# A decoder trunk on one core: the first layer's up-projections in the 512-column form, and one weight piece in four split by GpSimd

## The chip, the cores and the metric

The kernel runs on one core of a Trainium2 chip. A core has TensorE (PE in the profile, its weight loads PEld), VectorE (DVE), ScalarE (ACT), GpSimd (POOL) and SyncE (SP, which here only issues the weight loads). The metric is the device time of one execution in microseconds (us).

## The reference

One sequence of 256 tokens of width 2048 passes two layers, each a token mixer and a gated convolutional feed-forward network, every one behind a modulated RMS norm. Layer 0's mixer is a dilated attention of 16 heads, layer 1's a state-space layer.

```python
cs = silu(c)
for i in range(DEPTH):                     # DEPTH = 2
    mod = (cs @ ada_w[i] + ada_b[i])       # six parts of 2048: shift, scale, gate, twice
    sh1, sc1, g1, sh2, sc2, g2 = split(mod, 6)
    h = rms_norm(x, norm1_g[i]) * (1 + sc1) + sh1
    mix = dilated_attention(h, ...) if i == 0 else s5_mixer(h, ...)
    x = x + g1 * mix
    h = rms_norm(x, norm2_g[i]) * (1 + sc2) + sh2
    x = x + g2 * conv_ffn(h, ...)
return rms_norm(x, final_norm_g)

def conv_ffn(h, w_up, conv_w, conv_b, w_down):     # w_up: 2048 x 11264, w_down: 5632 x 2048
    a = h @ w_up
    a = conv_b + conv_w[0]*a[t-2] + conv_w[1]*a[t-1] + conv_w[2]*a[t]
    gate, up = split(a, 2)
    return (silu(gate) * up) @ w_down
```

All of it is float32.

## The kernel before

**Products in three terms.** Activations lie transposed in SBUF: 128 channels on the partitions, 256 tokens along the free dimension. Every float32 operand of a large matmul is split into a high part in the matmul's own format (fp32r) and a low part that holds the rest; a product is high x high + high x low + low x high.

**Streams and pieces.** Each weight matrix is a `Stream` of blocks of 128 output channels. A block consists of pieces: 8 (in the down-projections 8, 7 and 7) squares of 128x128, one DMA of 512 KB, number `j` in its pass, `i` the pass of a loop. For each piece SP loads `raw[j % ring]` (8 buffers, in the head passes 7), ACT copies it to `w_hi[j % LAG]` (L589), DVE subtracts to get `w_lo[j % LAG]` (L1145) and counts `lo_ready`, and PE multiplies. `LAG` is 4: ACT starts on piece j when PE has finished piece j - 4 (`piece_done`). SP loads a piece when the count `lo_ready` says that its buffer's last user has been split.

**Two forms on PE.** The narrow form has three matmuls of 256 columns a square (L1876 to L1878). The wide form, for streams in `WIDE`, has one of 512 columns (the high weights against the high and low activations side by side, L1871) and one of 256 (L1874, at a block's end L1870), into the two halves of one PSUM bank; the halves must be added afterwards. Layer 1's up-projections are wide, layer 0's narrow. In the up-projections blocks come in pairs (gate and up), 4 pieces a pair. In the wide form ACT copies a block's second half out of PSUM (L834, `tail`) and DVE adds the first (L1507, `join_halves`), which frees the bank (`block_out`); then ACT makes the third tap (L846), DVE the other two (L1521, L1524) and, once a pair, the gated product (L1533), ACT its high part (L863) and GpSimd its low part (L1773). In the narrow form the taps read PSUM and there is no tail and no join.

**Order.** Each engine's order is written out: `run_steps` calls the step of piece j and then whatever is `late` at j, so an engine stands at each wait in turn. In a wide pair that begins at piece 4p, ACT has a tail at 4p+4 and 4p+6 and a tap at 4p+5 and 4p+7; DVE has a join at 4p+4 and 4p+6 and two taps at 4p+5 and 4p+7. The low part of the gated product is at 4p+9 on GpSimd.

**Modulation.** The modulation vectors of later parts are computed beside the streams: SP loads pieces of `ada_w` (512 KB) and DVE adds each, scaled, into `acc` (L1051, the first of sixteen L1048). The first layer's up-projections carry 124 of them (`up0a` 3 passes of 24 pieces with 16 each, `up0a_end` 16 pieces with 12, `up0b` 3 of 24 with 16, `up0b_end` 16 with 16). The first head pass, `qkv0` (28 pieces, narrow), carries 32 (L1061, L1064), in its first 21 pieces.

**GpSimd before and in `qkv0`** makes factors of tables (L1681 to L1718), the first half before and at the start of `qkv0`, the second when the norm of all 16 tiles is there (`norm_lo`). Behind the attention output it sums squares for the norm (L1659, L1661). **The norm** then runs on DVE: mean (L1078), reciprocal (L1081), three short Newton instructions (L1083, L1085, L1088), then the tiles. Four pieces of the next stream are split ahead of a norm (`split_first`).

Of the kernel before, what the change touches and what calls it, by code (L numbers as in the profile page):

```python
# [23 lines left out]
F32 = mybir.dt.float32  # L24
# [6 lines left out]
P = 128  # L31
# [17 lines left out]
LAG = 4  # L49
# [7 lines left out]
ADA = 4  # L57
WIDE = {"qkv", "ssm_out", "up1a", "up1a_end", "down1a", "up1b", "up1b_end",
        "down1b"}
CHUNK = 4  # L60
NCH = T // CHUNK


class Stream:


    def __init__(self, name, base, blocks_before, slots, uses, count, pieces, ring, tight, ada, sum_due, take_due,
                 crossed):
        self.base, self.block0, self.count, self.pieces = base, blocks_before, count, pieces
        self.own_part = ada is not None and name != "down0a"  # L70
        self.name, self.ring, self.tight, self.slots, self.ada = name, ring, tight, slots, ada
        self.wide = name in WIDE
        self.length = len(pieces)
        self.sum_due, self.take_due = sum_due or self.length - 3, take_due or self.length + 1
        self.blocks = pieces[-1][0] + 1
        self.crossed = crossed
        self.uses = list(uses)
        assert self.length % ring == 0 and self.length % LAG == 0 and base % LAG == 0
        assert self.blocks % 2 == 0 and blocks_before % 2 == 0
        self.end_of = [max(j for j, p in enumerate(pieces) if p[0] == (b | 1 if b < crossed else b))  # L80
                       for b in range(self.blocks)]
# [6 lines left out]
    def number(self, i, j):  # L88

        return self.base + i * self.length + j  # L90

    def block(self, i, b):
# [109 lines left out]
def build(nc, a, out):  # L202
    st = plan()
    ctx = ExitStack()
    with ctx:
# [6 lines left out]
        def sem(name):  # L212
            return ctx.enter_context(nc.semaphore(name))
# [164 lines left out]
        ada_in = [sem(f"ada_in{s}") for s in range(ADA)]  # L378
        hi_ready, lo_ready, piece_done, block_out = sem("hi_ready"), sem("lo_ready"), sem("piece_done"), sem("block_out")
        cs_ready = sem("cs_ready")  # L380
        ada_summed, ada_used = sem("ada_summed"), sem("ada_used")
# [48 lines left out]
        def tails_before(name):  # L430

            n = 0
            for s in st.values():
                if s.name == name:
                    return n
                if s.wide and not s.name.startswith(("up", "qkv")):
                    n += s.count * s.blocks

        def ada_part_done(name):
# [37 lines left out]
        def _(sp):  # L477
# [31 lines left out]
            def weights(name, src, done=0):  # L509
                s = st[name]  # L510

                def load(i, j):
# [5 lines left out]
                    ahead = s.tight if isinstance(i, int) and i == 0 and j < s.ring else s.ring  # L518
                    wait(sp, lo_ready, n - ahead + 1)
                    sp.dma_start(raw[:, j % s.ring, 0:nk * P], src(i, blk)[:, k0 * P:(k0 + nk) * P]).then_inc(  # L520
# [48 lines left out]
        def _(act):  # L569
# [347 lines left out]
            act.wait_ge(mod_ready, 20)  # L917
            act.wait_ge(lo_ready, st["ssm_in"].base)
            load_bp(0)
# [96 lines left out]
        def _(dve):  # L1016
# [124 lines left out]
            def low(s):  # L1141
                def f(i, j):
                    _, _, nk, _ = s.pieces[j]
                    dve.wait_ge(hi_ready, s.number(i, j) + 1)
                    V.tensor_tensor(w_lo[:, j % LAG, 0:nk * P], raw[:, j % s.ring, 0:nk * P],  # L1145
                                    w_hi[:, j % LAG, 0:nk * P].bitcast(F32), ALU.subtract).then_inc(lo_ready, 1)
                    if s.ada:
# [501 lines left out]
        def _(pool):  # L1649
            G = nc.gpsimd  # L1650
            def square_step(k, number):

# [45 lines left out]
            for re, im in ((e_re, e_im), (ef[:, 2, :, 0, :], ef[:, 3, :, 0, :])):  # L1698
                if re is not e_re:
                    pool.wait_ge(norm_lo, KT)  # L1700
                link(G.memset(re[:, :, 0:1], 1.0))
# [38 lines left out]
            for hl in range(2):  # L1740
                late.setdefault(14 * hl + 14 + 11, []).append(mix(2, hl))
            run_steps(pool, s.count, s.length, lambda i, j: None, late)

            def residual(name, norm_number, carry=None, keep=False):
# [13 lines left out]
                if norm_number:  # L1758
                    for b in range(s.blocks):
                        late.setdefault(s.end_of[b] + 4, []).append(sq(b))  # L1760
                return run_steps(pool, s.count, s.length, lambda i, j: None, late, carry=carry, keep=keep)

            def up(name, carry):
# [12 lines left out]
                for pl in range(s.blocks // 2):  # L1776
                    late.setdefault(4 * pl + 9, []).append(low_act(pl))
                return run_steps(pool, s.count, s.length, lambda i, j: None, late, carry=carry, keep=True)

# [31 lines left out]
            for n in range(KT):  # L1811
                late.setdefault(2 * n + 4, []).append(magnitudes(n))
                late.setdefault(2 * n + 13, []).append(g_low(n))
            carry = run_steps(pool, s.count, s.length, lambda i, j: None, late, keep=True)

# [18 lines left out]
            for b in range(s.blocks):  # L1834
                late.setdefault(s.end_of[b] + 3, []).append(whole(b))
                late.setdefault(s.end_of[b] + 6, []).append(gate_low(b))
            carry = run_steps(pool, s.count, s.length, lambda i, j: None, late, carry=sooner(carry, 2), keep=True)
            residual("ssm_out", 3, carry)
# [6 lines left out]
        def _(pe):  # L1845
            mm = nc.tensor.matmul

            def products(s, hi, lo, ready, cross=False):


                def piece(i, j, signals, cut_at=None, rest=False):
# [4 lines left out]
                    if k0 == 0 or held:  # L1856
                        wait(pe, block_out, s.block(i, b) - (1, 2, 2, 3, 2, 1)[min(b, 5) if s.crossed else 0])
                    pe.wait_ge(lo_ready, n + 1)
                    o = home(s, b)
# [347 lines left out]
```

## Time and profile before

| | |
|---|---|
| time, median of 3 runs | 2781.56 us (2776.03 to 2781.61) |
| profiled execution, its own time | 2784.36 us |
| its span in the profile | 2782.6 us |
| granted TensorE clock, mean | 0.987 |
| PE, DVE, ACT, POOL busy | 97%, 81%, 45%, 17% |
| `qkv0` | about 60 to 150 us |
| up-projections of layer 0 | about 880 to 1117 us and 1242 to 1495 us |

Busy time is the union of an engine's instructions. A duration runs to the instruction's end, and the next one can start some 0.1 us before that, so what an instruction costs its engine is read from start to start. An instruction's duration includes what it waits for once it has been started.

### The profile page before, as it was taken

To read this page: it belongs to the slowest core of one execution; us is meant where nothing else is said; L and a number is where in the kernel's file an instruction comes from. 1 tells how busy PE (TensorE), PEld (TensorE's weight loads), DVE (VectorE), ACT (ScalarE), POOL (GpSimd) and SP (SyncE) were. 2 spreads that over 40 slices of the span, in tenths; PEclk is the share of its full clock that TensorE was granted. 3 is DMA by queue.
4 is the path that set the end of the run, shared out by engine and by line. 5 is a ranking of instruction groups with operands and counts; after the bars stand their busy time and mean duration, and the time that the engine had idled before them with its cause. 6 is when DMAs were issued, how large, how long until landed. Compare 5 with 4: busy or idle time off the path is not lost.

```text
span 2782.6 us, 55517 instructions
## 1 busy us (share of the span) xinstructions
PE 2705.5 (97%) x21388; PEld 2479.7 (89%) x21388; DVE 2260.8 (81%) x3001; ACT 1263.1 (45%) x1775; POOL 480.9 (17%) x461
## 2 busy tenths in 40 slices
PE   5998999999999999999999999999999999999998
PEld 1898888888899999999999999999788888888887
DVE  6997887777789988889989788998898875677755
ACT  2443444444434444434444344444365553455542
POOL 4162101101132000000011111244301100011122
PEclk8999999999999999999999999999999999999999
DMA  9999978778765888878988967778767766655563
GB/s 374 392 336 344 314 269 279 266 268 265 248 224 201 328 301 292 295 233 315 332 300 287 291 211 241 234 256 323 265 229 239 258 182 185 193 186 184 183 184 110
DMA packets 241846, 724.67 MB, mean 260 GB/s; under 512 B 51056, under 2 KB 60016, under 8 KB 240880
## 3 DMA queue, kind: packets, MB, share of 16 engines
q1 hardware_dynamic: 185184, 666.98, 70.0%
q10 hardware_dynamic: 56464, 54.95, 6.4%
q8 instruction: 136, 2.23, 0.3%
q14 instruction: 62, 0.51, 0.1%
HBM read 700.60 MB, written 25.43 MB: 261 GB/s over the span
## 4 chain that ended last, share of the span: by engine, by line
PE 88%; DVE 2%; POOL 1%; ACT 0%; issue 0%; DMA 0%; DVEq 0%; ACTq 0%; POOLq 0%
PE proj L1871 30%; PE proj L1874 14%; PE proj L1876 13%; PE proj L1877 12%; PE proj L1878 12%; PE proj L1870 1%; PE ps L2082 1%; PE ps L1992 1%; PE pmisc L1901 0%; PE pturn L2109 0%; PE ps L2109 0%; PE ps L1990 0%; PE pturn L2114 0%; PE ps L2114 0%; POOL work L1728 0%
## 5 line engine op out<-in xcount | busy, mean ns | idle before, releaser
L589 ACT ACTIVATE w_hi<-raw 128x1024 fp32r<-128x1024 f32 (+1 forms) x896 | 934.2, 1043 | 1077.6 <-PE proj L1878 422.9
L1145 DVE TENSOR_TENSOR w_lo<-raw,w_hi 128x1024 fp32r<-128x1024 f32 (+1 forms) x896 | 1110.2, 1241 | 353.8 <-ACT w_hi L589 350.9
L1871 PE MATMUL proj<-h_hl,w_hi 128*128 128x512 f32 x3008 | 1058.4, 399 | 2.8 <-DVE h_hl L1099 1.9
L1874 PE MATMUL proj<-h_hl,w_lo 128*128 128x256 f32 x2820 | 791.8, 281 | 0.0
L1871 PEld LDWEIGHTS proj<-h_hl,w_hi 128*128 128x128 f32 x3008 | 555.9, 188 | 124.8 <-issue 2.2
L1876 PE MATMUL proj<-h_hl,w_hi 128*128 128x256 f32 x2112 | 609.2, 288 | 20.1 <-DVE work L1321 7.5
L1877 PE MATMUL proj<-h_hl,w_hi 128*128 128x256 f32 x2112 | 600.7, 284 | 0.0
L1878 PE MATMUL proj<-h_hl,w_lo 128*128 128x256 f32 x2112 | 600.2, 284 | 0.0
L1874 PEld LDWEIGHTS proj<-h_hl,w_lo 128*128 128x128 f32 x2820 | 533.6, 189 | 7.1
L1876 PEld LDWEIGHTS proj<-h_hl,w_hi 128*128 128x128 f32 x2112 | 407.6, 193 | 27.7 <-issue 9.8
L1877 PEld LDWEIGHTS proj<-h_hl,w_hi 128*128 128x128 f32 x2112 | 408.7, 194 | 0.0
L1878 PEld LDWEIGHTS proj<-h_hl,w_lo 128*128 128x128 f32 x2112 | 408.4, 193 | 0.0
L1051 DVE SCALAR_TENSOR_TENSOR acc<-ada,cs,acc 128x1024 f32<-128x1024 f32 x285 | 390.1, 1369 | 0.1
L1876 PE MATMUL proj<-a_hl,w_hi 128*128 128x256 f32 x1216 | 345.4, 284 | 0.6 <-DVE a_hl L1365 0.6
L1877 PE MATMUL proj<-a_hl,w_hi 128*128 128x256 f32 x1216 | 344.1, 283 | 0.0
L1878 PE MATMUL proj<-a_hl,w_lo 128*128 128x256 f32 x1216 | 344.0, 283 | 0.0
L1773 POOL TENSOR_TENSOR a_hl<-work,a_hl 128x256 fp32r<-128x256 f32 (+1 forms) x88 | 110.0, 1250 | 1186.3 <-ACT a_hl L863 1186.3
L1871 PE MATMUL proj<-a_hl,w_hi 128*128 128x512 f32 x704 | 246.6, 399 | 0.0
L1876 PEld LDWEIGHTS proj<-a_hl,w_hi 128*128 128x128 f32 x1216 | 233.3, 192 | 1.4 <-DVE a_hl L1365 0.8
L1877 PEld LDWEIGHTS proj<-a_hl,w_hi 128*128 128x128 f32 x1216 | 233.4, 192 | 0.0
L1878 PEld LDWEIGHTS proj<-a_hl,w_lo 128*128 128x128 f32 x1216 | 233.4, 192 | 0.0
L1874 PE MATMUL proj<-a_hl,w_lo 128*128 128x256 f32 x672 | 188.7, 281 | 0.0
(261 smaller groups left out, 2359.4 us busy)
## 6 DMA issues: line engine op xcount, KB each, us to landing
ada<-in_ada_w SPq DMA_DIRECT2D x352, 512.0 KB, 5.9
raw<-in_w_up SPq DMA_DIRECT2D x352, 512.0 KB, 5.3
raw<-in_w_in SPq DMA_DIRECT2D x224, 512.0 KB, 6.0
raw<-in_w_down SPq DMA_DIRECT2D x128, 448.0 KB, 3.6
raw<-in_w_down SPq DMA_DIRECT2D x64, 512.0 KB, 3.8
raw<-in_w_out SPq DMA_DIRECT2D x32, 512.0 KB, 4.6
raw<-in_ssm_w_in SPq DMA_DIRECT2D x32, 512.0 KB, 4.9
raw<-in_ssm_w_gate SPq DMA_DIRECT2D x32, 512.0 KB, 5.5
```

The costliest lines, as they stand in the source:

```text
L589: nc.scalar.activation(w_hi[:, j % LAG, 0:nk * P], raw[:, j % s.ring, 0:nk * P], ACT.Copy).then_inc(hi_ready, 1)
L1051: V.scalar_tensor_tensor(out=v, in0=ada[:, slot, :], scalar=c, in1=v, op0=ALU.mult, op1=ALU.add).then_inc(ada_used, 1)
L1145: V.tensor_tensor(w_lo[:, j % LAG, 0:nk * P], raw[:, j % s.ring, 0:nk * P], w_hi[:, j % LAG, 0:nk * P].bitcast(F32), ALU.subtract).then_in ...
L1773: G.tensor_tensor(a_lo[:, dst, :], gated[:, pl % 2, :], a_hi[:, dst, :].bitcast(F32), ALU.subtract).then_inc(act_lo, 1)
L1870: mm(o, w_lo[:, j % LAG, w], hi[:, k, :], start=False, stop=False)
L1871: ins = mm(both, w_hi[:, j % LAG, w], hl[:, k].rearrange("p c t -> p (c t)"), start=(k == 0), stop=end)
L1874: ins = mm(o, w_lo[:, j % LAG, w], hi[:, k, :], start=False, stop=False)
L1876: mm(o, w_hi[:, j % LAG, w], hi[:, k, :], start=(k == (k0 if held else 0) and not rides), stop=False)
L1877: mm(o, w_hi[:, j % LAG, w], lo[:, k, :], start=False, stop=False)
L1878: ins = mm(o, w_lo[:, j % LAG, w], hi[:, k, :], start=False, stop=end and not carries)
L1992: ins = mm(ps1[:, g * T:(g + 1) * T], qk[:, hl, g, P:T], qk[:, hl, NG + g, :], start=True, stop=True)
L2082: ins = mm(e_ps[n % 2][rows, r, q, :], bp[rows, n % 2, q, r, :], u_rows[rows, n % 2, q, :], start=True, stop=True)
```

## The change

Layer 0's up-projections join `WIDE`. A table `SHARED` names streams in which the low part of every fourth piece, from piece 3 (in `qkv0` from 7), is made by GpSimd, with the same subtraction and a semaphore `lo_pool` of its own. In `qkv0` that is 6 pieces, in the up-projections of layer 0 it is 44. Those who waited for a count of `lo_ready` (SP before it overwrites a buffer, PE before a piece, ACT before it uses the upper buffers for other data) now wait for the low part of the one piece.

```diff
-WIDE = {"qkv", "ssm_out", "up1a", "up1a_end", "down1a", "up1b", "up1b_end",
+WIDE = {"up0a", "up0a_end", "up0b", "up0b_end", "qkv", "ssm_out", "up1a", "up1a_end", "down1a", "up1b", "up1b_end",
         "down1b"}
+SHARED = {"qkv0": 7, "up0a": 3, "up0a_end": 3, "up0b": 3, "up0b_end": 3}
...
+        self.pool_js = [j for j in range(SHARED.get(name, self.length), self.length, LAG)]
...
+        def low_done(eng, s, i, j, back=0):
+
+            if s.on_pool(j):
+                each = len(s.pool_js)
+                eng.wait_ge(lo_pool, i * each + (pool_before(s, j) + 1 - back * each))
+            else:
+                each = s.length - len(s.pool_js)
+                eng.wait_ge(lo_ready, i * each + (s.number(0, j) - pool_before(s, j) + 1 - back * each))
+
+        def place_free(eng, s, i, j, ahead):
+
+            if j >= ahead:
+                low_done(eng, s, i, j - ahead)
+            elif not (isinstance(i, int) and i == 0):
+                low_done(eng, s, i, j - ahead + s.length, 1)
+            elif s.base + j >= ahead:
+                m = s.base + j - ahead
+                before = [v for v in st.values() if v.base <= m][-1]
+                low_done(eng, before, *divmod(m - before.base, before.length))
...
-                    wait(sp, lo_ready, n - ahead + 1)
+                    place_free(sp, s, i, j, ahead)
...
-                    dve.wait_ge(hi_ready, s.number(i, j) + 1)
-                    V.tensor_tensor(w_lo[:, j % LAG, 0:nk * P], raw[:, j % s.ring, 0:nk * P],
-                                    w_hi[:, j % LAG, 0:nk * P].bitcast(F32), ALU.subtract).then_inc(lo_ready, 1)
+                    if not s.on_pool(j):
+                        dve.wait_ge(hi_ready, s.number(i, j) + 1)
+                        V.tensor_tensor(w_lo[:, j % LAG, 0:nk * P], raw[:, j % s.ring, 0:nk * P],
+                                        w_hi[:, j % LAG, 0:nk * P].bitcast(F32), ALU.subtract).then_inc(lo_ready, 1)
...
+            def fourth_low(s):
+                def f(i, j):
+                    if s.on_pool(j):
+                        nk = s.pieces[j][2]
+                        pool.wait_ge(hi_ready, s.number(i, j) + 1)
+                        G.tensor_tensor(w_lo[:, j % LAG, 0:nk * P], raw[:, j % s.ring, 0:nk * P],
+                                        w_hi[:, j % LAG, 0:nk * P].bitcast(F32), ALU.subtract).then_inc(lo_pool, 1)
+                return f
...
                 if re is not e_re:
+                    for j in range(st["qkv0"].length):
+                        fourth_low(st["qkv0"])(0, j)
                     pool.wait_ge(norm_lo, KT)
...
-                return run_steps(pool, s.count, s.length, lambda i, j: None, late, carry=carry, keep=True)
+                return run_steps(pool, s.count, s.length, fourth_low(s), late, carry=carry, keep=True)
...
-                    pe.wait_ge(lo_ready, n + 1)
+                    low_done(pe, s, i, j)
```

## Rows read from the trace of the kernel before

**Rows 1.** The page, part 1: busy time, share of the span and instructions.

```profile
PE 2705.5 (97%) x21388; PEld 2479.7 (89%) x21388; DVE 2260.8 (81%) x3001; ACT 1263.1 (45%) x1775; POOL 480.9 (17%) x461
```

**Rows 2.** The page, part 4: shares of the chain that ended last.

```profile
PE 88%; DVE 2%; POOL 1%; ACT 0%; issue 0%; DMA 0%; DVEq 0%; ACTq 0%; POOLq 0%
```

**Rows 3.** Windows: stretch, its length, busy us and instructions by engine, clock, DMA share, GB/s.

```profile
80.00:130.00 50.00, 47.85 (x444) 46.34 (x444) 49.06 (x43) 20.66 (x32) 0.00 (x0) 1.00 1.03 408
130.00:150.00 20.00, 20.00 (x226) 19.85 (x225) 14.28 (x21) 9.75 (x16) 0.00 (x0) 1.00 0.84 298
882.00:1117.00 235.00, 235.00 (x2112) 234.20 (x2112) 210.22 (x258) 119.88 (x169) 20.29 (x19) 0.99 0.79 283
1120.00:1240.00 120.00, 120.00 (x1059) 119.85 (x1059) 104.46 (x238) 47.83 (x54) 2.90 (x3) 1.00 0.81 260
1242.00:1495.00 253.00, 253.00 (x2282) 252.51 (x2281) 228.58 (x304) 121.93 (x165) 22.02 (x18) 1.00 0.85 304
```

**Rows 4.** Timeline of ScalarE in a narrow up-projection: start, duration, instruction [idle before].

```profile
1002.72 1.06 ACT L589 ACTIVATE w_hi<-raw 128x1024 fp32r<-128x1024 f32 x1 [0.91 <-PE proj L1878]
...
1014.24 1.06 ACT L589 ACTIVATE w_hi<-raw 128x1024 fp32r<-128x1024 f32 x1 [0.91 <-PE proj L1878]
```

**Rows 5.** Timeline of VectorE in a wide up-projection of layer 1.

```profile
2061.02 1.23 DVE L1145 TENSOR_TENSOR w_lo<-raw,w_hi 128x1024 fp32r<-128x1024 f32 x1 [0.39 <-ACT w_hi L589]
2062.16 0.96 DVE L1521 SCALAR_TENSOR_TENSOR work<-work 128x255 f32<-128x255 f32 x1
...
2064.77 1.28 DVE L1051 SCALAR_TENSOR_TENSOR acc<-ada,cs,acc 128x1024 f32<-128x1024 f32 x1
2065.96 0.42 DVE L1507 TENSOR_TENSOR work<-proj,work 128x256 f32<-128x256 f32 x1
...
2067.82 0.48 DVE L1521 SCALAR_TENSOR_TENSOR work<-work 128x255 f32<-128x255 f32 x1
...
2077.27 0.42 DVE L1507 TENSOR_TENSOR work<-proj,work 128x256 f32<-128x256 f32 x1
```

**Rows 6.** Timeline of GpSimd from 43 to 51 us.

```profile
45.64 1.93 POOL L1693 TENSOR_TENSOR before<-before 128x1024 f32<-128x1024 f32 x1
47.65 2.37 POOL L1694 TENSOR_TENSOR before<-before,raw 128x1024 f32<-128x1024 f32 x1
```

**Rows 7.** Timeline of VectorE from 46 to 51 us.

```profile
46.70 0.17 DVE L1081 RECIPROCAL rstd<-root 128x2 f32<-128x2 f32 x1 [0.27 <-ACT root L607]
...
47.81 2.22 DVE L1088 SCALAR_TENSOR_TENSOR rstd<-newton,rstd 128x2 f32<-128x2 f32 x1
```

**Rows 8.** Timeline of GpSimd in a wide up-projection of layer 1.

```profile
2050.07 0.74 POOL L1773 TENSOR_TENSOR a_hl<-work,a_hl 128x256 fp32r<-128x256 f32 x1 [8.52 <-ACT a_hl L863]
2061.37 1.47 POOL L1773 TENSOR_TENSOR a_hl<-work,a_hl 128x256 fp32r<-128x256 f32 x1 [10.57 <-ACT a_hl L863]
```

**Rows 9.** Timeline of VectorE in the second head pass, beside GpSimd's table work.

```profile
184.82 0.41 DVE L1321 TENSOR_TENSOR work<-proj,work 128x256 f32<-128x256 f32 x1
185.16 1.33 DVE L1145 TENSOR_TENSOR w_lo<-raw,w_hi 128x1024 fp32r<-128x1024 f32 x1
186.41 1.76 DVE L1051 SCALAR_TENSOR_TENSOR acc<-ada,cs,acc 128x1024 f32<-128x1024 f32 x1
```

**Rows 10.** Timeline of GpSimd: its last in the first head pass; its last square.

```profile
77.90 1.18 POOL L1685 TENSOR_TENSOR before<-before 128x64 f32<-128x64 f32 x1
...
873.70 0.72 POOL L1661 TENSOR_TENSOR sumsq<-sumsq,square 128x256 f32<-128x256 f32 x1
```

**Rows 11.** Timeline of VectorE at the norm ahead of the first up-projection.

```profile
874.79 1.23 DVE L1145 TENSOR_TENSOR w_lo<-raw,w_hi 128x1024 fp32r<-128x1024 f32 x1
...
876.64 0.16 DVE L1083 TENSOR_TENSOR newton<-rstd 128x2 f32<-128x2 f32 x1
...
877.04 0.16 DVE L1088 SCALAR_TENSOR_TENSOR rstd<-newton,rstd 128x2 f32<-128x2 f32 x1
```

**Rows 12.** The page, part 6: issues, KB each, median us from issue to landing.

```profile
raw<-in_w_up SPq DMA_DIRECT2D x352, 512.0 KB, 5.3
```

More of the change, by code:

```diff
@@ L90, in number, with on_pool @@
         return self.base + i * self.length + j
+    def on_pool(self, j):
+        return j in self.pool_js
     def block(self, i, b):
@@ L379, in build @@
         hi_ready, lo_ready, piece_done, block_out = sem("hi_ready"), sem("lo_ready"), sem("piece_done"), sem("block_out")
+        lo_pool = sem("lo_pool")
         cs_ready = sem("cs_ready")
@@ L437, in tails_before, with pool_before @@
                     n += s.count * s.blocks
+        def pool_before(s, j):
+            n = sum(v.count * len(v.pool_js) for v in st.values() if v.base < s.base)
+            return n + sum(v < j for v in s.pool_js)
+        def low_done(eng, s, i, j, back=0):
[14 more added lines that the diff above has]
+                low_done(eng, before, *divmod(m - before.base, before.length))
         def ada_part_done(name):
@@ L917, in _ @@
             act.wait_ge(mod_ready, 20)
-            act.wait_ge(lo_ready, st["ssm_in"].base)
+            low_done(act, st["down0b"], 0, 46)
+            low_done(act, st["down0b"], 0, 47)
             load_bp(0)
@@ L1741, in _ @@
                 late.setdefault(14 * hl + 14 + 11, []).append(mix(2, hl))
-            run_steps(pool, s.count, s.length, lambda i, j: None, late)
+            run_steps(pool, s.count, s.length, fourth_low(s), late)
             def residual(name, norm_number, carry=None, keep=False):
@@ L1760, in residual @@
                         late.setdefault(s.end_of[b] + 4, []).append(sq(b))
-                return run_steps(pool, s.count, s.length, lambda i, j: None, late, carry=carry, keep=keep)
+                return run_steps(pool, s.count, s.length, fourth_low(s), late, carry=carry, keep=keep)
             def up(name, carry):
@@ L1813, in _ @@
                 late.setdefault(2 * n + 13, []).append(g_low(n))
-            carry = run_steps(pool, s.count, s.length, lambda i, j: None, late, keep=True)
+            carry = run_steps(pool, s.count, s.length, fourth_low(s), late, keep=True)
             s = st["gate"]
@@ L1836, in _ @@
                 late.setdefault(s.end_of[b] + 6, []).append(gate_low(b))
-            carry = run_steps(pool, s.count, s.length, lambda i, j: None, late, carry=sooner(carry, 2), keep=True)
+            carry = run_steps(pool, s.count, s.length, fourth_low(s), late, carry=sooner(carry, 2), keep=True)
             residual("ssm_out", 3, carry)
```

## The prediction

> **What bounds the kernel now.** I read the page first. TensorE (PE) is busy for 97% of the span and VectorE (DVE) for 81%, GpSimd (POOL) for 17% [rows 1]; the chain that ended last is 88% PE [rows 2]. So only what shortens PE's work, or keeps it from waiting, can gain. Shares over the span hide the stages, so I read the windows next. In the two stages that the change rewrites (the first layer's up-projections) PE is busy for the whole of both windows at a clock of 0.99 to 1.00, while DVE is busy for 210.22 of 235 us and 228.58 of 253 us, 90%; DMA has 0.79 and 0.85 of its time in use [rows 3]. PE sets the pace there and DVE has a tenth in hand. In the first head pass it is otherwise: from 80 to 130 us DVE has 49.06 of 50 us and DMA 1.03, while PE sits idle for 2 us; from 130 to 150 us PE is full and DVE has room [rows 3].
>
> **Part one: the 512-column form.** A pair of blocks is four weight pieces. In the narrow form ScalarE's (ACT) splits of corresponding pieces come 11.52 us apart (1002.72, 1014.24) [rows 4]; in the wide form, which layer 1 uses already, DVE's joins come 11.31 us apart (2065.96, 2077.27) [rows 5]. There are 88 + 88 pieces, 44 pairs: PE's floor falls by 44 x 0.21 = 9.2 us. That is the whole gain to be had, 0.33% of the span; the one long matmul replaces two short ones at nearly the price of both.
>
> The form adds two copies a pair on ACT, hidden: ACT is busy for half of the window [rows 3]. It adds two joins a pair on DVE, each 0.34 us from its start to the next instruction's (184.82 to 185.16) [rows 9]. The filter taps keep their length but now read SBUF twice, not PSUM and SBUF.
>
> **Part two: every fourth low part on GpSimd.** It takes 1.14 us a pair off DVE (start to start: 2061.02 to 2062.16) [rows 5]. Its price on POOL: the nearest rows are full two-operand subtractions and additions of the same 128x1024 shape, 2.37 us [rows 6]. (A 256-column one takes 0.74 us free and 1.47 us where it waits for DVE [rows 8].) Latency is no danger: a piece's high part is ready some 7 us before PE wants the low one, as PE has three pieces of 2.83 us (11.31 / 4) left and ACT needs about 1.5; waiting out a DVE instruction (1.2 us) and 2.4 us fit.
>
> The danger is what POOL does to DVE meanwhile. At 47.65 us POOL starts a 2.37 us operation; at 47.81 DVE starts an instruction on two elements a lane which in its other uses takes 0.16 us, and it takes 2.22 us, ending with POOL's [rows 6, 7]; the same line takes 0.16 us at 877.04 [rows 11]. A DVE instruction with one SBUF input, at 46.70 in the middle of POOL's operation of 45.64, takes its 0.17 us and no more [rows 6, 7]. So a POOL operation and a DVE instruction with two SBUF inputs exclude each other, for the whole length. The same with the roles changed: POOL's 256-column operation that starts during a low part ends 0.6 us after it, and the tap behind it takes 0.96 instead of 0.48 us: 0.48 us held [rows 5, 8]. Against the 0.74 us that it takes alone, some 0.26 us of start-up are not held. So a 1024-column low part on POOL holds DVE off for 2.37 - 0.26 = 2.1 us, to save 1.14.
>
> The Trainium skill puts this as a rule (SBUF — State Buffer, "SBUF: two separate sides"): the pair of ports that DVE and GpSimd share is an exclusive lock, held for the whole instruction, and a DVE instruction with two SBUF inputs needs it. Its Perfetto Trace Analysis ("Optimizing Scalar/DVE Operations") allows offloading from a saturated DVE and adds that between these two it might not help. The rows above bear out the lock; were DVE really relieved, the change would gain its 9 us (rival A).
>
> The budget of one pair, before: (210.22/235 and 228.58/253, so 0.899) x 11.52 = 10.36 us. After: 10.36 - 1.14 + 0.68 (joins) = 9.90 us of DVE's own, plus 2.1 held by the low part = 12.0 us. POOL's other operation of a pair (the activation's low part, 0.48 us held) shows hardly at all in the busy time of before, as it fell into idle time and beside taps that read PSUM; with no idle left and taps on SBUF it counts, 0.3 more: 12.3 us. What runs beside POOL comes off: joins (one SBUF input), when POOL happens to win the lock just ahead of one, and DVE's waits for ACT between taps. In a dense stretch 0.34 of a hold of 0.46 us was covered so, the low part behind the join stretched by only 0.12 us (185.16), while where no join followed the add took 1.76 for 1.28 us [rows 9]. But a pair has two joins among some ten changes of hands, and one hold covers one join: I take 0.2 us. That gives 12.1 us a pair against PE's 11.31: DVE with POOL becomes the bound of these stages.
>
> Adds of the modulation are not even: nearly one a piece in the first 20 of 24 pieces, none in the last or first few. The mean over a pass is what counts as long as DVE's lag fits the buffers; PE needs a join before the block after next starts, two pieces (5.65 us) after the last matmul of the block that is joined, so DVE may run some 4.7 us late before PE stands still. That is absorbed once in each of the two stages, since the down-projections behind them leave DVE at 104.46 of 120 us [rows 3]: -9.4 us at most.
>
> Sum for the stages: 44 x (12.1 - 11.52) = +25.5, less 9.4, = +16 us. Bounds: all of POOL's time hidden, PE at its new floor: -9.2; nothing hidden and no lag absorbed, 44 x (12.3 - 11.52) = +34.
>
> **The first head pass.** Six low parts (pieces 7, 11, ... 27) go to POOL, which is free there: its table work ends at 79 us [rows 10], and what it does next waits for the second half of the normed tiles, behind this pass. Four fall where DVE is at 98% and DMA at 1.03 [rows 3]. If the DMA is the true bound, each costs nothing; if DVE is, each costs 2.1 - 1.14 = 0.96 (+3.8 us), or saves 1.14 should POOL's hold be hidden (-4.6). Loads are issued only when a low part has freed a buffer, so the two are tied; near to a saturated DVE I take +2.
>
> **The start of the first up-projection.** Its piece 3 now runs on POOL behind the squares that end at 874.42; its high part is ready by 874.79, when DVE takes it up today. So POOL holds from about 874.8 to 877.2. DVE, 1.14 us earlier, reaches the Newton steps; the first has its two inputs in SBUF (876.64, 0.16 us) and waits until 877.2: +0.5 us [rows 10, 11]. Elsewhere low part 3 is early and costs nothing.
>
> The other waits: the loads wait on one piece's low part instead of a count. Their order is the same, the buffer ring is 8 pieces deep (22 us) against a landing of about 5 us [rows 12], so a lag of 4.7 us is covered: 0. POOL's activation low part now stands behind a low part of the weights; nobody needs it for many pieces: 0.
>
> **Total** +16 + 2 + 0.5 = +18.5 us on the profiled execution's own 2784.4 us (span 2782.6). The median of the runs is 2781.6, 2.8 below it: 2800 us.
>
> **Rivals.**
> A. Faster: POOL's operation fits where DVE waits anyway. For it: before, DVE has 1.16 us a pair idle, and 1.41 with a floor of 11.31 and 9.90 of its own; with 0.68 us of joins that is 2.1, just what the hold needs. Against it: POOL starts when the high part is ready, while DVE is in the middle of its queue, and where adds are dense DVE has no idle time. Decides if more than 1 us of each hold is hidden. Time: 2781.6 - 9.2 + 0 to 3 = 2774.
> B. Gain and loss cancel: DVE runs at 11.5 a pair, hidden about 0.8 us of the hold. 2781.6 +/- 5.
> C. More than additive: the lag makes ACT wait for joins (its tap stands behind one, and the next high part behind that), and PE's stops repeat. For it: ACT's queue is in order. Against: DVE has 3.3 us of other work between a join and the low part that needs it. Nothing hidden and this on top: +34 + 4 + 6 = 2826.
> D. The change doesn't do what it says: the wide matmuls give no shorter pair because weight loading binds. Against: layer 1's rows show 11.31. Then the effect is B's or mine with 9 us more, inside C's end.
>
> **How the numbers follow.** The result hangs on how much of a 2.1 us hold is hidden. Mine (0.1 to 0.6 us hidden, 2788 to 2815): 0.50. A: 0.24. B: 0.16. C and D: 0.10. Range 2773 to 2818: it takes in A's time, leaving out A's tail and most of C. The likeliest case's own range is 2788 to 2815. A measurement of this kernel tells about 0.2%, 5.6 us, from no change. Faster 0.24, same 0.16, slower 0.60.
>
> **What would show it.** Right: in the up stages DVE's two-input instructions beside POOL's low parts take up to 2 us more (low parts and adds of 2 to 3.4 us), POOL's low parts take 2.4 to 3.6 us, DVE's busy share nears 1, PE waits at block starts on DVE's join, and four pieces are 11.8 to 12.3 us apart. In the head pass PE's idle time grows by a few us; at about 876.6 us one tiny DVE instruction takes 0.7 us. Wrong: pairs 11.3 us apart with PE full (rival A), DVE instructions of normal length beside POOL's, or a POOL low part far from 2.4 us when nothing contends.

## The result, and the profile after

The changed kernel takes 2828.9 us (median of 4 runs, 2828.0 to 2830.0) against 2780.3 us before: a ratio of 1.0172, 95% interval 1.0160 to 1.0184. It is 48.6 us slower. The forecast was 2800 us, 18.5 us slower, with a range up to 2818: the right side and, in the main, the right mechanism, but under two fifths of the loss.

The page after, parts 1 and 4, beside [rows 1, 2]:

```profile
PE 2706.7 (96%) x19980; PEld 2406.3 (85%) x19980; DVE 2328.6 (82%) x3039; ACT 1286.0 (45%) x1863; POOL 611.1 (22%) x511
...
PE 70%; DVE 15%; issue 4%; POOL 1%; ACT 1%; DMA 1%; DVEq 0%; ACTq 0%; POOLq 0%
```

The busy shares over the span hardly differ. The chain does: PE has gone from 88 to 70%, and 15% of the span is now DVE's. The windows after show where (columns as in [rows 3]). The first two are in the head pass. The last three are the first up-projection, the down-projection behind it and the second up-projection, each from its first PE instruction to that of the next stage:

```profile
80.00:130.00 50.00, 43.87 (x417) 42.98 (x417) 48.85 (x36) 19.96 (x30) 16.03 (x7) 1.00 0.99 395
130.00:150.00 20.00, 20.00 (x226) 19.85 (x226) 14.73 (x20) 7.99 (x12) 5.12 (x2) 1.00 0.84 285
884.00:1166.50 282.50, 263.27 (x1600) 222.68 (x1601) 267.61 (x306) 143.17 (x229) 77.00 (x42) 0.97 0.76 261
1166.50:1296.00 129.50, 127.79 (x1122) 127.42 (x1120) 110.20 (x284) 49.23 (x52) 1.06 (x1) 1.00 0.79 249
1296.00:1569.90 273.90, 255.61 (x1603) 218.49 (x1602) 263.20 (x298) 136.39 (x216) 77.14 (x43) 0.99 0.82 291
```

The same three stages of the kernel before, read in the same way:

```profile
880.40:1139.50 259.10, 259.10 (x2304) 258.21 (x2305) 234.11 (x287) 131.90 (x187) 21.77 (x21) 0.99 0.81 289
1139.50:1267.10 127.60, 127.60 (x1123) 127.45 (x1122) 108.13 (x280) 48.80 (x51) 1.41 (x1) 1.00 0.78 247
1267.10:1523.00 255.90, 255.90 (x2305) 255.41 (x2305) 233.87 (x278) 125.45 (x173) 24.84 (x21) 1.00 0.86 312
```

(So the windows of [rows 3] at 1120 and 1242 us begin some 20 and 25 us ahead of their stages: 1242 us is when SP issues the second up-projection's first load.) PE stood still for 19 of 282.5 us and 18 of 273.9 us where it was full before. DVE is busy for 95%; of the 25.6 us that it is not, 14.4 us stand ahead of the second tap and the product, which wait for the DVE instruction before them, and 7.8 us are nine waits for ACT's tap. The first half of the up-projections went from 259.1 to 282.5 us, the second from 255.9 to 273.9, the down-projections behind them from 127.6 to 129.5 and 134.5 to 134.6, and the first of these stages begins 3.6 us later: 47 us of the loss stand there. A dense pair on DVE after (timeline, 13.02 us from join to join):

```profile
1012.57 0.41 DVE L1541 TENSOR_TENSOR work<-proj,work 128x256 f32<-128x256 f32 x1
1012.90 1.21 DVE L1179 TENSOR_TENSOR w_lo<-raw,w_hi 128x1024 fp32r<-128x1024 f32 x1
1014.03 1.27 DVE L1084 SCALAR_TENSOR_TENSOR acc<-ada,cs,acc 128x1024 f32<-128x1024 f32 x1
1015.23 0.47 DVE L1555 SCALAR_TENSOR_TENSOR work<-work 128x255 f32<-128x255 f32 x1
1015.85 0.48 DVE L1558 SCALAR_TENSOR_TENSOR work<-work 128x254 f32<-128x254 f32 x1 [0.15 <-DVE work L1555]
1016.25 3.43 DVE L1179 TENSOR_TENSOR w_lo<-raw,w_hi 128x1024 fp32r<-128x1024 f32 x1
1019.60 0.41 DVE L1541 TENSOR_TENSOR work<-proj,work 128x256 f32<-128x256 f32 x1
...
1023.90 1.76 DVE L1084 SCALAR_TENSOR_TENSOR acc<-ada,cs,acc 128x1024 f32<-128x1024 f32 x1
1025.59 0.41 DVE L1541 TENSOR_TENSOR work<-proj,work 128x256 f32<-128x256 f32 x1
```

and GpSimd in the same pair:

```profile
1016.07 2.53 POOL L1690 TENSOR_TENSOR w_lo<-raw,w_hi 128x1024 fp32r<-128x1024 f32 x1 [4.51 <-ACT w_hi L621]
1023.78 0.80 POOL L1818 TENSOR_TENSOR a_hl<-work,a_hl 128x256 f32 x1 [5.18 <-ACT a_hl L895]
```

The low part that DVE would start at 1016.25 takes 3.43 us where its neighbour takes 1.21: 2.2 us held, all of it. GpSimd's second, shorter operation costs an add 0.48 us more (1.76). The join that could have run beside GpSimd stands behind the held instruction. PE waits for the joins (PE's waits in the first up-projection, 884 to 1166 us; who for whom, total us, times, longest):

```profile
PE proj L1916 <- DVE work L1541: 18.9, 17, 2.4
```

The granted clock is a small part of it at most. Behind four such stops of 2.2 us it is at the lower of its two levels (1.2 GHz) for 3.4 us, at 931.4, 958.7 and 1160.1 us in the first up-projection and at 1341.0 in the second. At the price that a row of the next section shows, some 1.7 us each, that is an estimate of 7 of the stages' 41 us; in a run below without any such fall in the up-projections (taps on PSUM with GpSimd's low parts) they took 284.7 and 277.7 us.

### The profile page after: what moved, and what is told of

The parts are those of the page before. It is cut to its first block, busy times and chain, and to the rows that moved or that the text cites. A ratio compares the mean times of both kernels' runs of the same rounds, so it can differ in the third digit from the quotient of the medians.

```text
span 2827.1 us, 52944 instructions
## 1 busy us (share of the span) xinstructions
PE 2706.7 (96%) x19980; PEld 2406.3 (85%) x19980; DVE 2328.6 (82%) x3039; ACT 1286.0 (45%) x1863; POOL 611.1 (22%) x511
## 4 chain that ended last, share of the span: by engine, by line
PE 70%; DVE 15%; issue 4%; POOL 1%; ACT 1%; DMA 1%; DVEq 0%; ACTq 0%; POOLq 0%
PE proj L1916 32%; PE proj L1919 15%; PE proj L1921 6%; DVE acc L1084 6%; PE proj L1922 6%; PE proj L1923 6%; DVE w_lo L1179 5%; DVE work L1555 1%; PE proj L1915 1%; DVE work L1558 1%; DVE work L1541 1%; PE ps L2037 1%; ACT w_hi L621 1%; PE ps L2127 1%; PE pmisc L1946 0%
## 5 line engine op out<-in xcount | busy, mean ns | idle before, releaser
L1916 PE MATMUL proj<-h_hl,w_hi 128*128 128x512 f32 x4416 | 1565.5, 401 | 42.8 <-DVE work L1541 37.1
L1179 DVE TENSOR_TENSOR w_lo<-raw,w_hi 128x1024 fp32r<-128x1024 f32 (+1 forms) x846 | 1084.8, 1283 | 345.4 <-ACT w_hi L621 342.1
L1919 PE MATMUL proj<-h_hl,w_lo 128*128 128x256 f32 x4140 | 1165.0, 281 | 0.0
L1916 PEld LDWEIGHTS proj<-h_hl,w_hi 128*128 128x128 f32 x4416 | 820.7, 189 | 235.1 <-issue 27.4
L1919 PEld LDWEIGHTS proj<-h_hl,w_lo 128*128 128x128 f32 x4140 | 786.7, 190 | 9.0
L1084 DVE SCALAR_TENSOR_TENSOR acc<-ada,cs,acc 128x1024 f32<-128x1024 f32 x285 | 425.3, 1492 | 0.1
L1818 POOL TENSOR_TENSOR a_hl<-work,a_hl 128x256 fp32r<-128x256 f32 (+1 forms) x88 | 101.2, 1150 | 814.1 <-ACT a_hl L895 814.1
L1921 PE MATMUL proj<-h_hl,w_hi 128*128 128x256 f32 x704 | 208.2, 296 | 21.9 <-DVE work L1355 8.0
L1690 POOL TENSOR_TENSOR w_lo<-raw,w_hi 128x1024 fp32r<-128x1024 f32 x50 | 137.1, 2743 | 357.3 <-ACT w_hi L621 357.2
L878 ACT ACTIVATE work<-work 128x256 f32<-128x256 f32 x176 | 105.0, 596 | 229.2 <-DVE work L1541 229.1
L1922 PE MATMUL proj<-h_hl,w_hi 128*128 128x256 f32 x704 | 201.8, 287 | 0.0
L1923 PE MATMUL proj<-h_hl,w_lo 128*128 128x256 f32 x704 | 201.6, 286 | 0.0
L1921 PEld LDWEIGHTS proj<-h_hl,w_hi 128*128 128x128 f32 x704 | 137.3, 195 | 27.0 <-issue 10.7
```

The lines of the kernel that those rows point to most:

```text
L878: nc.scalar.activation(conv[:, pl % 2, side, :], whole[:, side, :] if s.wide else proj[side][:, 0:T], ACT.Identity, bias=tap_b[:, fb, side ...
L1084: V.scalar_tensor_tensor(out=v, in0=ada[:, slot, :], scalar=c, in1=v, op0=ALU.mult, op1=ALU.add).then_inc(ada_used, 1)
L1690: G.tensor_tensor(w_lo[:, j % LAG, 0:nk * P], raw[:, j % s.ring, 0:nk * P], w_hi[:, j % LAG, 0:nk * P].bitcast(F32), ALU.subtract).then_in ...
L1818: G.tensor_tensor(a_lo[:, dst, :], gated[:, pl % 2, :], a_hi[:, dst, :].bitcast(F32), ALU.subtract).then_inc(act_lo, 1)
L1916: ins = mm(both, w_hi[:, j % LAG, w], hl[:, k].rearrange("p c t -> p (c t)"), start=(k == 0), stop=end)
L1919: ins = mm(o, w_lo[:, j % LAG, w], hi[:, k, :], start=False, stop=False)
```

## The experiments

All were run beside the kernel before on the same chip; ratios are to it, with 95% intervals.

**The form alone.** `SHARED` empty.

```diff
-SHARED = {"qkv0": 7, "up0a": 3, "up0a_end": 3, "up0b": 3, "up0b_end": 3}
+SHARED = {}
```

> The 512-column form in the first layer's up-projections, all low parts on VectorE. Theory (the lock): what costs time is that each low part on GpSimd holds VectorE off for 2.2 us to save it 1.14 us. Without it a pair of blocks costs VectorE 4 x 1.14 (low parts) + 2.3 (taps and product) + 0.7 (joins) + 0.5 (held by the activation's low part) = 8.1 us plus 1.2 us for each modulation add, so 12.9 us where four adds fall in a pair and 11.3 us (TensorE's floor) where two or fewer do; half of the pairs are dense, so 11.3 to 11.8 us a pair against 11.52 before: 2771 to 2793 us in all, 2781 as one number. Rival (the form): the joins and the taps on SBUF are what costs, and GpSimd's share helps a little as it was meant to: 2828 us or more.

Measured: 2786.1 us, ratio 1.0015 (1.0006 to 1.0023). Both up-projections got shorter (258.6 and 253.8 us), but the down-projections behind them paid it back with interest (132.5 and 136.0 us against 127.6 and 134.5). So the form is no gain, and it is only a tenth of the loss. The rival is out.

What is paid behind the stage is one stop. The down-projection comes to the last gated product some 8 us after its start, and in the first one GpSimd's low part of it, behind DVE's taps and product and ACT's high part, isn't there until 10.9 us (GpSimd and PE in this run; then the clock behind the stop, columns as in [rows 3]):

```profile
1149.69 1.06 POOL L1818 TENSOR_TENSOR a_hl<-work,a_hl 128x256 fp32r<-128x256 f32 x1 [11.29 <-ACT a_hl L895]
```

```profile
1150.80 0.40 PE L1921 MATMUL proj<-a_hl,w_hi 128*128 128x256 f32 x1 [3.12 <-POOL a_hl L1818]
```

```profile
1151.00:1154.40 3.40, 3.40 (x17) 3.40 (x17) 2.28 (x4) 1.06 (x1) 0.00 (x0) 0.51 0.86 220
```

PE stands for 3.12 us. Behind that the granted clock is at the lower of its two levels (1.2 GHz) for 3.4 us, in which PE ran 17 matmuls; the kernel before ran 31 of the same form in the same stretch. That is some 1.7 us more, and the two make up all but 0.1 of the 4.9 us. In the second down-projection the stop is 1.26 us, with no fall of the clock. The kernel before has no such stop in either.

**GpSimd alone.** The up-projections narrow as before, all low parts of the change on GpSimd.

```diff
-WIDE = {"up0a", "up0a_end", "up0b", "up0b_end", "qkv", "ssm_out", ...
+WIDE = {"qkv", "ssm_out", ...
```

> All low parts of the change on GpSimd (head pass and up-projections), the up-projections in the narrow form as before. Theory (the lock): VectorE's own work in a pair falls to 9.2 us and 2.2 us are held, 11.4 us a pair on the mean, with taps that read PSUM and run beside GpSimd; dense pairs (four adds) need 11.8 to 12.7 us against TensorE's 11.52, the others nothing: +5 to +20 us in the up-projections and +3 in the head pass, 2788 to 2803 us. Rival (the form): 2780 us or less, since VectorE is relieved.

Measured: 2785.7 us, ratio 1.0011 (1.0002 to 1.0021), below what was expected. The up-projections took 258.9 and 256.0 us: GpSimd's 44 low parts cost nothing there. Timelines of this run, GpSimd and DVE, show a part of the reason:

```profile
1062.48 2.41 POOL L1690 TENSOR_TENSOR w_lo<-raw,w_hi 128x1024 fp32r<-128x1024 f32 x1 [4.70 <-ACT w_hi L621]
```

```profile
1061.58 0.48 DVE L1555 SCALAR_TENSOR_TENSOR work<-proj,work 128x255 f32<-128x255 f32 x1
1062.20 0.48 DVE L1558 SCALAR_TENSOR_TENSOR work<-proj,work 128x254 f32<-128x254 f32 x1
1062.88 2.29 DVE L1567 TENSOR_TENSOR work<-work 128x256 f32<-128x256 f32 x1 [0.19 <-DVE work L1558]
```

The second tap reads PSUM and runs in its 0.48 us beside GpSimd; only the product with both inputs in SBUF is held, here for 1.86 us. Over all 44 products the mean is 1.71 us against 0.43 before, so 1.3 us are held where the wide form has 2.2, and DVE's busy time in the two stages rose by 0.19 us a pair. DVE had 1.07 us a pair idle in these stages before, so PE notices nothing. The two reasons aren't told apart by this run. The Trainium skill says the same of the operands (SBUF — State Buffer, "Who interferes with whom"): a DVE instruction with at most one SBUF input, outside the 2-port performance modes, doesn't contend with GpSimd. The trace agrees, 0.48 us beside GpSimd as without it.

**The head pass alone.** `SHARED = {"qkv0": 7}`, the rest as before.

> Only the six low parts of the first head pass on GpSimd, all else as before. Theory (the lock): four of them fall where VectorE is at 98 per cent and each costs it 1 us net; in the changed kernel the first load of the up-projections comes 3.2 us later than before, and this run should be slower by the same: 2783 us (2781 to 2786). Rival: the 3.2 us come from elsewhere (norm, chance), then 2780 us.

Measured: 2784.9 us, ratio 1.0007 (0.9999 to 1.0016): some 2 us, at the edge of what can be told. The first up-projection begins 1.9 us later in its profile. Single profiles scatter by as much: over all of this case, that stage begins at 879.6 to 882.7 us in the six with the head pass as before (mean 881.4) and at 880.9 to 885.9 us in the nine with it changed (mean 883.5). The forecast's +2 stands.

**GpSimd writes but hardly reads.** In the up-projections GpSimd subtracts 16 columns and fills the other 1008 with zeros.

```diff
+                        if s.name != "qkv0":
+                            G.tensor_tensor(w_lo[:, j % LAG, 0:16], raw[:, j % s.ring, 0:16],
+                                            w_hi[:, j % LAG, 0:16].bitcast(F32), ALU.subtract)
+                            for c in range(8):
+                                ins = G.memset(w_lo[:, j % LAG, max(16, c * P):(c + 1) * P].bitcast(F32), 0.0)
+                            ins.then_inc(lo_pool, 1)
```

> The changed kernel, but in the up-projections GpSimd makes only the first 16 columns of its low parts by subtraction and fills the other 1008 with zeros in eight pieces, so it reads almost nothing from SBUF and is busy for about as long (the product's low term is left out for these weights). Theory (the lock is on reading): VectorE is relieved of 1.14 us a pair and is not held by it; pairs of 11.3 to 11.6 us; 2780 - 9 + 3 (head pass, unchanged) = 2774 us, up to 2785 where adds are dense. Rival (order and lateness: low parts that come late to TensorE from another queue, or a wait behind ScalarE's queue): as slow as the changed kernel, 2815 us or more.

Measured: 2776.5 us, ratio 0.9979 (0.9970 to 0.9988). With the order, the queues and the semaphores of the change, but without the reading, 52 us are gone and the form's gain is there: 254.0 and 251.0 us for the two halves. GpSimd and DVE in this run:

```profile
1060.24 0.22 POOL L1694 TENSOR_TENSOR w_lo<-raw,w_hi 128x16 fp32r<-128x16 f32 x1 [4.38 <-ACT w_hi L621]
1060.40 1.21 POOL L1697 MEMSET w_lo<- 128x112 f32 x8
```

```profile
1060.55 1.27 DVE L1084 SCALAR_TENSOR_TENSOR acc<-ada,cs,acc 128x1024 f32<-128x1024 f32 x1
```

An add with two SBUF inputs takes its 1.27 us beside eight fills that write SBUF. GpSimd was busy for 1.4 us and not 2.5, less than was expected of the run, so it shows the hold and not the lateness to be the cause only together with the run with lighter adds. That a DVE instruction with two SBUF inputs contends with a GpSimd instruction that reads SBUF, not with one that only writes it, is also in the Trainium skill (same page and section); these rows bear it out.

**Half the dose.** Every eighth piece of the up-projections on GpSimd, 22 in all.

```diff
-        self.pool_js = [j for j in range(SHARED.get(name, self.length), self.length, LAG)]
+        self.pool_js = [j for j in range(SHARED.get(name, self.length), self.length,
+                                           LAG if name == "qkv0" else 2 * LAG)]
```

> The changed kernel with half as many low parts on GpSimd in the up-projections (every eighth piece, 22 instead of 44). Theory (a budget of VectorE's time per pair, all of GpSimd's hold added to it): the mean of a pair is 11.4 us without GpSimd's low parts, each adds 2.2 - 1.14 = 1.1 us, so with one in two pairs 11.9 us; between the wide form alone (2786 us) and the change (2829 us), a little below the middle as some of it still fits into idle time: 2800 to 2807 us. Rival (a step: one low part in GpSimd's order is harmless, two in a row are not): 2788 us or less.

Measured: 2805.4 us, ratio 1.0092 (1.0077 to 1.0108). 0, 22 and 44 low parts give 2786, 2805 and 2829 us, 0.9 and then 1.1 us for each. The first of the three has the head pass as before; from the start of the first up-projection to the end of the second down-projection the profiles give 780.9, 800.0 and 820.5 us, 0.87 and then 0.93 us for each. That is near the price 2.2 - 1.14 = 1.06 of the budget. It is a sum, not a step.

**Lighter adds.** The change whole, but every second modulation add of the up-projections works on 64 columns.

```diff
-                    V.scalar_tensor_tensor(out=v, in0=ada[:, slot, :], scalar=c, in1=v,
+                    V.scalar_tensor_tensor(out=v[:, 0:n], in0=ada[:, slot, 0:n], scalar=c, in1=v[:, 0:n],
...
+                                      64 if s.name.startswith("up0") and k % 2 else MODW)
```

> The changed kernel, but in the up-projections every second modulation add works on 64 columns of its 1024 (all loads and waits stay; these parts of the modulation are left out of the sum). Theory (budget): VectorE saves about 1.05 us in each of 62 adds, 1.5 us a pair; 12.4 - 1.5 = 10.9 us is under TensorE's 11.31, also in most dense pairs, so the whole loss goes though GpSimd still holds VectorE off as long: 2780 - 9 + 4 (head pass and norm) = 2775 us, up to 2785. Rival (lateness: low parts of another queue, or ScalarE's waits, stop TensorE whatever VectorE's load): 2810 us or more.

Measured: 2776.3 us, ratio 0.9984 (0.9975 to 0.9994). GpSimd holds DVE as long as ever, as GpSimd's and DVE's rows of this run show:

```profile
991.81 2.41 POOL L1691 TENSOR_TENSOR w_lo<-raw,w_hi 128x1024 fp32r<-128x1024 f32 x1 [4.38 <-ACT w_hi L621]
```

```profile
992.12 2.18 DVE L1084 SCALAR_TENSOR_TENSOR acc<-ada,cs,acc 128x64 f32<-128x64 f32 x1
...
999.88 0.27 DVE L1084 SCALAR_TENSOR_TENSOR acc<-ada,cs,acc 128x64 f32<-128x64 f32 x1
```

The 64 columns take 2.18 us beside GpSimd and 0.27 without it. Yet the whole loss is gone, since DVE has room again (busy for 468.5 of 505.1 us in the two stages). GpSimd's low parts are ready 2.49 us behind the high part at the median and 3.55 at most, in the change 2.69 and 3.52, and in the change's up-projections PE never waits for one of them: lateness is no cause.

**ScalarE's tap one step later**, behind the next high part.

```diff
-                    late.setdefault(4 * pl + 4 + s.wide, []).append(tap2(pl, 0))
-                    late.setdefault(4 * pl + 6 + s.wide, []).append(tap2(pl, 1))
+                    late_tap = 2 if name.startswith("up0") else s.wide
+                    late.setdefault(4 * pl + 4 + late_tap, []).insert(0, tap2(pl, 0))
+                    late.setdefault(4 * pl + 6 + late_tap, []).insert(0, tap2(pl, 1))
```

> The changed kernel, but ScalarE makes its tap one step later in the up-projections, behind the next piece's high part and not ahead of it, so that a late join no longer keeps that high part back. Theory (budget): the high parts were early enough; VectorE is the bound and now gets its taps later: 2829 us, 2827 to 2840. Rival (coupling: ScalarE's wait for the join makes the high parts late and VectorE idle, some 0.7 us a pair): 2800 to 2815 us.

Measured: 2836.6 us, ratio 1.0206 (1.0190 to 1.0222). Taking the coupling through ScalarE (the forecast's rival C) apart in this way gives nothing back; DVE's waits for ACT in the change, 7.8 us for its tap and 1.5 for its high parts in both stages together, are all that could have come from it directly.

**The form in the second half only**, no low parts on GpSimd (`WIDE` without `up0a`, `up0a_end`).

> The 512-column form only in the second half of the first layer's up-projections, no low parts on GpSimd. In the run with the form alone this half took 2.1 us less than before and the down-projection behind it 1.5 us more, while the first half gained 0.5 and lost 4.9 behind it. Theory (budget, and lag that is paid back later): 2781 us, no difference that can be told (2778 to 2783). Rival (the form gains where the adds are spread evenly): 2777 us or less.

Measured: 2781.4 us, ratio 1.0001 (0.9992 to 1.0010). As expected: 2.2 us won in the stage, 1.5 paid behind it.

**Taps on PSUM**, with GpSimd's low parts.

```diff
-                        V.tensor_tensor(whole[:, side, :], proj[side][:, 0:T], whole[:, side, :], ALU.add
-                                        ).then_inc(block_out, 1)
+                        V.tensor_tensor(whole[:, side, :] if layer else proj[side][:, 0:T], proj[side][:, 0:T],
+                                        whole[:, side, :], ALU.add).then_inc(block_out if layer else conv2, 1)
```

(ACT's tap and DVE's two read `proj[side]`, and the second tap frees the bank.)

> The changed kernel, but in the first layer's up-projections the join writes its sum back to PSUM and the taps read PSUM, as in the narrow form; VectorE has the same instructions. Theory (what is beside the hold decides): in the narrow form the two taps ahead of the product ran beside GpSimd's low part and hid 0.9 us of its 2.4 and most of the activation's; in the wide form both taps need SBUF twice, so nothing is hidden. With taps on PSUM some 1.2 us a pair come back, 12.6 - 1.2 = 11.4 us: 2785 us (2778 to 2800). Rival (work alone counts: the joins are what tips VectorE over, wherever they write): 2826 us or more, as the bank now comes free only behind the second tap.

Measured: 2833.0 us, ratio 1.0188 (1.0174 to 1.0201). My theory missed. The bank comes free later, and that may take what the first effect gives. The same without GpSimd shows the size of this second effect:

> The form alone with taps on PSUM, all low parts on VectorE. Theory: only the activation's low part (0.5 us held a pair) can now be hidden: against 2786 us for the form alone 2 to 8 us less, 2781 us (2777 to 2785). Rival (the operands don't matter): 2786 us.

Measured: 2799.1 us, ratio 1.0062 (1.0048 to 1.0076), 13 us above the form alone, though the instructions are the same in number and shape; only their operands lie elsewhere. And with the head pass as before:

> As the run with taps on PSUM and GpSimd's low parts, but the head pass as before. Theory: 3 us less than that run, the head pass's own cost: 2782 us (2775 to 2797). Rival: the same as that run.

Measured: 2830.0 us, ratio 1.0175 (1.0161 to 1.0189): 3 us less than with the head pass changed, as expected of that difference; the level was missed with the first of the three. PE's waits in the run without GpSimd, from 890 to 1130 us:

```profile
PE proj L1918 <- DVE work L1560: 7.4, 13, 1.0
```

PE waits for the second tap, up to 1.0 us at a time. Whether a tap on PSUM hides a hold in the wide form is therefore not settled by these three: GpSimd's low part at 1029.94 us in the first of them again fell on an add, which took 3.42 us.

**Four banks and not two**, with and without GpSimd's low parts.

```diff
+        def bank_of(s, b):
+
+            return (proj[0], proj[1], ps0, pturn)[b % 4] if s.name.startswith("up0") else proj[b % 2]
...
-                        wait(pe, block_out, s.block(i, b) - (1, 2, 2, 3, 2, 1)[min(b, 5) if s.crossed else 0])
+                        spare = 3 if s.name.startswith("up0") and not (isinstance(i, int) and b < 2) else 1
+                        wait(pe, block_out, s.block(i, b) - ((1, 2, 2, 3, 2, 1)[min(b, 5)] if s.crossed else spare))
```

> The changed kernel, but the up-projections of the first layer use four PSUM banks in turn and not two, so that TensorE may start a block while the joins of three before it are open: a late join stops it two blocks later. Theory (VectorE's budget is the bound, and the banks decide only how far dense and light pairs even out): mean of a pair 12.4 us against 12.6 now, as the dense pairs' excess is worked off in the light ones: 5 to 12 us less than the change, 2821 us. Rival (release: what stops TensorE is the late bank as such): most of the 48 us come back, 2795 us or less.

Measured: 2830.0 us, ratio 1.0175 (1.0159 to 1.0190), no better than the change, where 5 to 12 us less were expected. PE's waits from 890 to 1130 us moved from the join to the low part:

```profile
PE proj L1921 <- DVE w_lo L1183: 10.0, 6, 2.5
PE pturn L1921 <- DVE w_lo L1183: 3.5, 3, 1.4
```

The bank was where PE met the lag, not its cause. The first up-projection got 4.5 us shorter (278.0), the down-projection behind it 3.0 us longer (132.5), with the same stop of 3.11 us for the last gated product's low part as in the form alone, where the change has one of 1.71: what was evened out was paid there.

> The 512-column form alone with four banks, all low parts on VectorE. Theory (budget): the mean of a pair is 11.0 to 11.4 us, so with dense and light pairs evened out TensorE keeps its 11.31: 2786 - 7 = 2779 us (2775 to 2783). Rival (the low-part buffers or the down-projection behind, where the lag is paid, decide): 2786 us as with two banks.

Measured: 2781.3 us, ratio 0.9995 (0.9986 to 1.0004). Here the banks give 5 us: the stages take 255.4 and 251.2 us, 8.4 us less than before and so nearly the full gain of the form, and the down-projections 132.6 and 137.6. No version that computes everything is faster than the kernel before.

## Why the prediction was right and wrong

- **PE's floor falls by 9.2 us**: right. Where DVE had room (the runs that write only, with lighter adds) the two stages took 5.1 + 4.9 and 4.9 + 5.0 us less.
- **A hold of 2.1 us against 1.14 saved**: right, 2.2 us (3.43 - 1.21). POOL's low part took 2.34 us at least and 2.61 at the median, for 2.37 forecast.
- **What of it is hidden, 0.2 us a pair, and the activation's low part, 0.3 us**: too kind where adds are dense. In the pair shown nothing is hidden and the second hold costs 0.48. DVE's products in pairs with three adds bear this out, in the change and in the form alone:

```profile
1404.24 0.43 DVE L1567 TENSOR_TENSOR work<-work 128x256 f32<-128x256 f32 x1 [0.19 <-DVE work L1558]
1416.99 0.43 DVE L1567 TENSOR_TENSOR work<-work 128x256 f32<-128x256 f32 x1 [0.19 <-DVE work L1558]
```

```profile
1372.99 0.43 DVE L1567 TENSOR_TENSOR work<-work 128x256 f32<-128x256 f32 x1 [0.19 <-DVE work L1558]
1384.67 0.43 DVE L1567 TENSOR_TENSOR work<-work 128x256 f32<-128x256 f32 x1 [0.19 <-DVE work L1558]
```

  They are 12.75 and 11.68 us apart: 1.07 us net for a low part, and with the 1.14 saved 2.2 us held. Over both stages DVE's busy time rose by 0.86 us a pair against the form alone, which makes 2.0 us held at the mean, for 1.9 forecast.
- **A pair as long as DVE's busy time**: the step that failed in the pair's cost. The forecast counted all of DVE's idle time before, 1.16 us a pair, as room. DVE's busy time came out near the forecast's 12.1, 530.8 us in the two stages or 12.06 a pair with the stages' starts in it, with some luck: it rose by 1.43 a pair and not by 1.74, from 10.64 and not from 10.36. But 0.58 us a pair stayed idle. More than half of that is the gaps between dependent taps and product (up to 0.15 and 0.19 us each): an engine that sets the pace has them in its cycle, though not in its busy time. Summed from the rows, a pair costs DVE three low parts (3.4), two joins (0.7), taps and product with their gaps (2.3), holds (2.2 + 0.5) and 1.2 for each add: 9.1 + 1.2 n, 12.5 at the mean of 2.8 adds. It gives 12.7 and 13.9 for three and four adds, where the products are 12.7 to 13.0 and 13.8 us apart. The stages gave 556.4 / 44 = 12.65, starts included.
- **The stages' base.** The forecast took 11.52 a pair before and 12.1 after, +0.58; the stages by PE's first instructions gave 515.0 / 44 = 11.70 and 12.65, with the stops at their starts in both. Their difference, 0.94 x 44, is the 41.4 us. Even the forecast's worst case for the stages, +34 with nothing hidden and nothing absorbed, lies below it, as DVE's idle time is in none of its terms.
- **9.4 us of lag absorbed behind the stages**: the second step that failed, and with it the 0 for the activation's low part, of which the forecast said that nobody needs it for many pieces. The down-projection needs the last pair's some 8 us after its start. DVE makes the last product 7.4 and 5.7 us behind the stages' ends (1173.86, 1575.62), and 6.0 and 5.1 us behind them in the run that writes only, where DVE has room: 2 us of lag were carried over both ends and not 9.4. The down-projections didn't hide even these but got 1.9 + 0.1 us longer, the first by PE's stop of 1.71 us for that low part. The versions that ended the stages sooner with DVE as the bound paid more there: 4.9 + 1.5 us in the form alone, 5.0 + 3.1 with four banks. DVE's 104.46 of 120 us busy was read as room; by its own limits the stage has 108.13 of 127.60, and the room is not where the last product waits, behind low parts and adds that are ahead of it in DVE's order.
- Of the 25 us by which the stages' 41.4 us exceed the forecast's +16, the lag makes 9.4 and the pair's cost the other 16 (44 x 0.36). The rest of the 48.6 us is 3.6 ahead of the stages, 2.0 in the down-projections and 1.6 that no stage named here shows.
- **The head pass, +2**: right (2 us by its own run, 3.2 us in the profile after). **The norm, +0.5**: right in place and size (0.59 for 0.16 us), by DVE and GpSimd after:

```profile
879.78 0.59 DVE L1116 TENSOR_TENSOR newton<-rstd 128x2 f32<-128x2 f32 x1
```

```profile
878.02 2.34 POOL L1690 TENSOR_TENSOR w_lo<-raw,w_hi 128x1024 fp32r<-128x1024 f32 x1 [0.66 <-ACT w_hi L621]
```

- **Rivals.** A, which had 0.24, would have needed 1 us of each hold hidden: in the narrow form that is nearly so, in the wide form not. C came nearest with 2826, and its first part, nothing hidden, is what the rows show; the rest of its number stood for a coupling through ACT, which the later tap didn't show, and so it came near in part by luck.
- **What the sum of parts would have said**: the form alone costs 4 us and GpSimd alone 4 (nearly all in the head pass), both together 48. Each takes from the same 1.07 us that DVE had idle in a pair, a third of it in gaps. By DVE's busy time in the two stages the form takes 0.57 of it, GpSimd's low parts in the narrow form 0.19 and in the wide form 0.86 more; one fits, two don't.

Open is what a version would give in which the wide form's taps hide the hold and the bank is free at once; it wasn't tried.

## What to carry to other kernels

To move work from VectorE to GpSimd, write down what GpSimd holds (here 2.2 us to save 1.14) and which VectorE instructions can run beside it: here the taps and joins with one input in SBUF. Budget the busiest engine per period with its gaps and its dense periods, and compare that with the pace-setter's period; above it the whole excess is lost in each period, below it nothing. Don't book a lag as absorbed behind the stage: look up when the next stage needs the last result (here 8 us after its start), and what stands ahead of that result in each engine's order.

## What was not expected of the hardware

The price of GpSimd's low part depends on what meets it: 1.3 us of DVE held at the mean where taps with one input in PSUM stood beside (0 us in the time of 44 of them, with stages of 258.9 and 256.0 us against 259.1 and 255.9, as DVE had room for the rest), 2.0 us at the mean, and some 1.0 us in the time of each, where the taps too had both inputs in SBUF. And 64 columns of an add, 0.27 us alone, take 2.18 us when they meet it, as two elements took 2.22 us before: the hold goes by GpSimd's instruction and not by the size of the one held.

A PE stop of 3.12 us cost 4.8: behind it the granted clock was at 1.2 GHz for 3.4 us.
